# One decoder step on one core: the output projection in three f32r products, attention operands staged in DRAM, the bias rows made early

## What was changed

The output projection takes high and low parts of the mixed rows and of w_out, as f32r, in three products; ScalarE makes the high parts, VectorE the rows' low parts, and GpSimd the weights' low parts, in the first tile. To make room, most queries, the keys and the values are stored to DRAM at the end of the first stage and are loaded per tile from there. The bias rows are multiplied before the first feature block, stored right behind the first two weight loads on the same DMA queue and read back after the loop of weight loads. The stores of the updated state are now awaited in the first stage.

```diff
                 for u in range(2):
                     load_w(0, u, D_Q + u * P)
+                sp.wait_ge(S("brow"), 1)
+                sp.dma_start(bias_d, bm(brow[0:AH], P)).then_inc(S("bias_out"), 16)
                 with sp.Fori(1, FT_DN // 2) as n:
                     for u in range(2):
                         load_w(n, u, D_Q + (2 * n + u) * P)
+                sp.wait_ge(S("bias_out"), 16)
+                (four loads of biasS from bias_d)
...
+                sp.dma_start(v_d, vt).then_inc(S("kept"), 16)
+                sp.dma_start(k_d, kf).then_inc(S("kept"), 16)
+                sp.dma_start(q_d[:, 0], qf[0]).then_inc(S("kept"), 16)
+                sp.dma_start(ksw_d, ksw).then_inc(S("kept"), 16)
...
-                sp.wait_ge(S("brow"), 1)
-                sp.dma_start(bias_d, bm(brow[0:AH], P)).then_inc(S("bias_out"), 16)
-                sp.wait_ge(S("bias_out"), 16)
-                (four loads of biasS from bias_d)
+                sp.dma_start(q_d[:, 1], qf[1]).then_inc(S("kept"), 16)
+                sp.dma_start(q_d[:, 2], qf[2]).then_inc(S("kept"), 16)
                 sp.wait_ge(S("S1"), 1)
                 for a in range(2):
-                    sp.dma_start(state_rows(O["state_S_sample"], a), S0[a * PR:(a + 1) * PR]).then_inc(L("states_out"), 16)
-                sp.wait_ge(S("o1"), 16 * 7)
+                    sp.dma_start(state_rows(O["state_S_sample"], a), S0[a * PR:(a + 1) * PR]).then_inc(S("o1"), 16)
+                sp.wait_ge(S("kept"), 16 * 6)
+                sp.wait_ge(S("o1"), 16 * 9)
...
-            sp.dma_start(qst, qf[:, :, bass.ds(rows, P)]).then_inc(S("att_in"), 16)
-            sp.dma_start(kst, kf[:, bass.ds(rows, 2 * P)]).then_inc(S("att_in"), 16)
-            sp.dma_start(kswst, ksw[:, bass.ds(rows, 2 * P)]).then_inc(S("att_in"), 16)
+            sp.dma_start(qst[:, 0:3], q_d[:, :, bass.ds(rows, P)]).then_inc(S("att_in"), 16)
+            sp.dma_start(qst[:, 3], q3[:, bass.ds(rows, P)]).then_inc(S("att_in"), 16)
+            sp.dma_start(kst, k_d[:, bass.ds(rows, 2 * P)]).then_inc(S("att_in"), 16)
+            sp.dma_start(kswst, ksw_d[:, bass.ds(rows, 2 * P)]).then_inc(S("att_in"), 16)
...
+                load_queries(sp, 0)
                 load_conv(sp, 0)
-                (two loads of halves of wout)
+                for i, k in enumerate(ORDER):
+                    sp.dma_start(staged[i], I["w_out"][0, k * P:(k + 1) * P, :]).then_inc(S(f"wout{k}"), 16)
+                load_values(sp, 0)
...
+                    if first:
+                        for i, k in enumerate(ORDER):
+                            g.wait_ge(S("woutH"), i + 1)
+                            g.tensor_tensor(woutL[:, k], staged[i], woutH[:, k].bitcast(F32), ALU.subtract).then_inc(S("woutL"), 1)
...
+                def low_first(t):
+                    v.wait_ge(S("mixA"), t + 1)
+                    V.tensor_tensor(mixL[:, 0:4], bank(4)..., mixH[:, 0:4].bitcast(F32), ALU.subtract).then_inc(S("mixAL"), 1)
+                def low_second(t):
+                    v.wait_ge(S("mixB"), t + 1)
+                    V.tensor_tensor(mixL[:, 4:8], bank(4)..., mixH[:, 4:8].bitcast(F32), ALU.subtract).then_inc(S("mixBL"), 1)
...
-                def project(R, src, k0, k1, first=0, halves=(0, 1)):
+                def project(k0, k1, first=0):
                     for k in range(k0, k1):
-                        for n in halves:
-                            mm = T.matmul(bank(2 + n)[0:R], src[:, k, :], wout[:, k, n * 512:(n + 1) * 512], start=(k == first), stop=(k == (first - 1) % KD))
+                        for i, (x, w) in enumerate(((mixH, woutH), (mixL, woutH), (mixH, woutL))):
+                            for n in range(2):
+                                mm = T.matmul(bank(2 + n), x[:, k, :], w[:, k, n * 512:(n + 1) * 512],
+                                              start=(k == first and i == 0), stop=(k == (first - 1) % KD and i == 2))
```

More of the change, by code:

```diff
@@ L193, in program @@
         gbd_d = dram("gbd_d", 2, DEC, NH)
+        q_d = dram("q_d", P, 3, TOK)
+        k_d = dram("k_d", P, P + TOK)
+        ksw_d = dram("ksw_d", P, P + TOK)
+        v_d = dram("v_d", P, NT + 2, P)
         cst = mem.take(C_END)
@@ L215, in program @@
         gb = mem.take(NT + 1, 16)
[L216 to L220, removed]
+        q3 = mem.take(TOK)
+        qdec = mem.take(4, DEC)
         mixD = mem.take(KD, DEC)
@@ L262, in program @@
         cwrow = mem.take(P)
-        szt = mem.take(2, 512)
         ydT = mem.take(FT_DN, DEC)
+        kf = mem.take(P + TOK)
+        ksw = mem.take(P + TOK)
+        vt = mem.take(NT + 2, P)
+        q_room = mem.take(4 * D)
+        qf = [q_room[:, f * TOK:(f + 1) * TOK] for f in range(3)] + [q3]
+        S0 = mem.take(HH, HD)
+        szt = S0.rearrange("p d e -> p (d e)")[:, 0:2 * 512].rearrange("p (u c) -> p u c", u=2)
         xp = mem.take(2, XP + 1)
@@ L339, in _ @@
                         load_w(n, u, D_Q + (2 * n + u) * P)
+                sp.wait_ge(S("bias_out"), 16)
+                skew = bias_d.rearrange("h p m -> h (p m)")[:, P - 1:P - 1 + P * (3 * P - 1)].rearrange("h (p m) -> p h m", m=3 * P - 1)
+                for g in range(2):
+                    for a in range(2):
+                        sp.dma_start(biasS[:, 4 * g + 2 * a:4 * g + 2 * a + 2], skew[:, 4 * g + a:4 * g + a + 3:2, 0:2 * P]).then_inc(L("biasS"), 16)
                 sp.dma_start(kc, I["cache_k"][0].rearrange("b t h d -> t b (h d)")).then_inc(L("kc"), 16)
-                sp.dma_start(relb[0:32, :], I["rel_bias"]).then_inc(L("kc"), 16)
                 sp.dma_start(sinkN, I["att_sink"][0].partition_broadcast(P)).then_inc(L("kc"), 16)
@@ L539, in chain @@
                     v.wait_ge(S("dve_decode"), tick[0])
-                chain(nc.vector.memset(relb[32:33, :], -BIG))
-                v.wait_ge(L("kc"), 16 * (3 + DEC))
-                nc.vector.tensor_copy(relr[0:33], bm(relb[0:33], DEC)).then_inc(S("relr"), 1)
+                v.wait_ge(L("kc"), 16 * (2 + DEC))
+                v.wait_ge(S("small"), 48)
+                v.wait_ge(S("relb"), 1)
+                nc.vector.tensor_copy(relr[0:33], bm(relb[0:33], DEC))
                 nc.vector.tensor_copy(sinkB.rearrange("p (g a f) -> p g a f", g=2, a=2), sinkN.rearrange("p (g f a) -> p g a f", g=2, a=2))
@@ L773, in _ @@
                 project(4, 0)
-                pe.wait_ge(S("small"), 32)
+                pe.wait_ge(S("small"), 48)
+                pe.wait_ge(S("relb"), 1)
+                pe.wait_ge(S("cst"), 16)
                 pe.wait_ge(S("tok_out1"), 4)
@@ L778, in _ @@
                     nc.tensor.transpose(bank(6)[:, 24 * f:24 * f + 24], strow[0:24, f * P:(f + 1) * P], ident[0:24, 0:24])
-                nc.tensor.transpose(bank(7)[:, 0:48], cwrow[0:48, :], ident[0:48, 0:48]).then_inc(S("st_psum"), 1)
+                nc.tensor.transpose(bank(7)[:, 0:48], cwrow[0:48, :], ident[0:48, 0:48])
+                nc.tensor.matmul(bank(7)[0:AH, P:4 * P], relb[0:33, :], cst[0:33, C_HOT:C_HOT + 3 * P], start=True, stop=True).then_inc(S("st_psum"), 1)
                 pe.wait_ge(S("hnL0"), 5)
@@ L861, in cached_keys, with state_products @@
                     mm.then_inc(S("kcT_ps"), 1)
-                def bias_rows():
+                def state_products():
                     pe.wait_ge(S("kcT"), 1)
-                    pe.wait_ge(S("relr"), 1)
-                    nc.tensor.matmul(bank(6)[0:AH, 0:3 * P], relb[0:33, :], cst[0:33, C_HOT:C_HOT + 3 * P], start=True, stop=True).then_inc(S("bias_ps"), 1)
-                def state_products():
                     pe.wait_ge(S("kqS"), 1)
@@ L889, in program @@
         own.close()
-        mem = room("mix", WORDS - ALL - MIX, until_mixed)
-        wout = mem.take(KD, D)
+        PROJ = 2 * KD * D + 2 * KD * P
+        parts = room("projection_parts", PROJ, until_mixed, F32R)
+        woutH, woutL = parts.take(KD, D), parts.take(KD, D)
+        mixH, mixL = parts.take(KD, P), parts.take(KD, P)
+        mem = room("mix", WORDS - ALL - MIX - PROJ, until_mixed)
         wr = mem.take(KD, NG + NE)
@@ L922, in program @@
         sq = mem.take(2 * NH * HD)
-        r_, vn, vn2, tmp, tmpk, o_, osq, gz, og = (mem.take(NH, HD) for _ in range(9))
+        r_, tmp, tmpk = (mem.take(NH, HD) for _ in range(3))
+        pairs = [mem.take(2, NH, HD) for _ in range(3)]
+        vn, vn2, o_, osq, gz, og = (x[:, i] for x in pairs for i in range(2))
         Sst = mem.take(4, HD)
@@ L926, in program @@
         xT2 = mem.take(KD, P)
+        staged = [x.rearrange("p a h d -> p (a h d)") for x in pairs] + [x.rearrange("p a q -> p (a q)") for x in pT] + [hh_, xs2, xT2.rearrange("p k c -> p (k c)")]
+        ORDER = (4, 5, 6, 7, 0, 1, 2, 3)
         ss16, m16, r16 = mem.take(16), mem.take(16), mem.take(16)
@@ L1033, in _ @@
                 g.memset(qblk, 0.0).then_inc(S("qblk0"), 1)
+                g.memset(mixH.bitcast(F32), 0.0).then_inc(S("mix0"), 1)
```

(85 more changed lines are left out.)

55 lines of the change are left out of this document (31 added, 24 removed).

## The computation

```python
hn = rmsnorm(h, norm_mix)
aq, ak, av, dq, dk, dv, db, da, dz = jnp.split(hn @ w_in, IN_OFFSETS, axis=-1)
o_att = attn_prompt(aq, ak, av, rel_bias, att_sink)      # window 128, bias by distance
o_dn, conv_new, S_new = gated_deltanet(dq, dk, dv, db, da, dz, conv_prev, S0, conv_w, ...)
h = h + jnp.concatenate([o_att, o_dn], axis=-1) @ w_out  # (1032 x 1024) @ (1024 x 1024)
h = h + hier_moe(rmsnorm(h, norm_ffn), ...)              # 32 experts, top 2
h = h + (p @ w_pp) * jax.nn.sigmoid(rmsnorm(h, norm_ple) @ w_pg)
```

## The kernel as it stood

| | before |
|---|---|
| median of 3 runs | 1308.56 us (1307.52 to 1314.72) |
| profiled execution, its own time | 1312.34 us |
| span of its records | 1310.5 us |
| TensorE, matmul busy | 1211.2 us, 92% |
| VectorE busy | 761.4 us, 58% |
| ScalarE busy | 580.9 us, 44% |
| GpSimd busy | 196.0 us, 15% |
| mean granted TensorE clock | 0.969 |

### Profiler output for the unedited kernel

How to read it: one execution, slowest core, us unless ns; L and a number is a source line. 1 busy time by engine, 2 the same in 40 slices (tenths; PEclk the granted TensorE clock), 3 DMA queues, 4 the chain that set the end, 5 groups by cost and what they waited for, 6 DMA issues and landing times. The chain is left out here.

```text
span 1310.5 us, 23308 instructions
## 1 busy us (share of the span) xinstructions
PE 1211.2 (92%) x8623; PEld 913.4 (70%) x8623; DVE 761.4 (58%) x1366; ACT 580.9 (44%) x1048; POOL 196.0 (15%) x270
## 2 busy tenths in 40 slices
PE   5999999994899999999999868799999999999996
PEld 4568999994566776767767635567776667656885
DVE  2323555451746648658567328577777677765564
ACT  3322223420433443444344312677777677774332
POOL 1000000001011211211112000222332223210110
PEclk9999999997998999999999988899999999999999
DMA  6212325325520320311302129489999999962651
GB/s 211 83 54 66 97 84 150 101 62 104 179 71 2 101 84 16 100 52 48 100 7 77 49 68 384 167 303 364 379 362 383 367 378 365 356 238 99 222 180 65
DMA packets 92075, 215.51 MB, mean 164 GB/s; under 512 B 14955, under 2 KB 57659, under 8 KB 79086
## 3 DMA queue, kind: packets, MB, share of 16 engines
q1 hardware_dynamic: 74206, 171.91, 38.1%
q10 hardware_dynamic: 8320, 26.07, 5.4%
q0 software_dynamic: 9504, 16.93, 3.4%
HBM read 183.33 MB, written 45.68 MB: 175 GB/s over the span
## 5 line engine op out<-in xcount | busy, mean ns | idle before, releaser
L1829 DVE SCALAR_TENSOR_TENSOR expert_parts<-expert_weights,lasting,expert_parts 128x512 fp32r<-128x512 f32 x264 | 181.7, 747 | 47.1 <-ACT expert_parts L1821 30.3
L795 PE MATMUL psum<-split_parts 128*128 128x344 f32 x1224 | 196.6, 321 | 0.0
L1773 PE MATMUL psum<-expert_parts,row_parts 128*128 128x512 f32 x792 | 192.5, 399 | 4.2 <-DVE row_parts L1802 3.8
L795 PEld LDWEIGHTS psum<-split_parts 128*128 128x128 f32 x1224 | 193.8, 188 | 1.1 <-issue 0.6
L1821 ACT ACTIVATE expert_parts<-expert_weights,lasting 128x512 fp32r<-128x512 f32 x264 | 173.1, 713 | 29.0 <-DMA expert_weights<-in_w_up 16.4
L1773 PEld LDWEIGHTS psum<-expert_parts,row_parts 128*128 128x128 f32 x792 | 148.5, 191 | 35.8 <-DVE row_parts L1802 4.0
L1791 PE MATMUL psum<-expert_weights,experts 128*128 128x512 f32 x264 | 119.2, 594 | 3.6 <-DMA expert_weights<-in_w_down 2.5
L1445 PE MATMUL psum<-mix 128*128 128x512 f32 x256 | 121.1, 618 | 0.7 <-ACT mix L1311 0.7
L1496 PEld LDWEIGHTS psum<-mix 64*64 64x64 f32 x2560 | 85.4, 135 | 41.8 <-issue 41.5
L1496 PE MATMUL psum<-mix 64*64 64x64 f32 x2560 | 96.4, 222 | 14.6 <-DVE mix L1148 8.6
L1006 POOL TENSOR_TENSOR mix<-mix,lasting 128x8 f32<-128x8 f32 (+2 forms) x33 | 44.0, 1343 | 318.1 <-DVE mix L1104 243.3
(11 more groups left out here) (393 smaller groups left out, 1745.3 us busy)
## 6 DMA issues: line engine op xcount, KB each, us to landing
expert_weights<-in_w_gate SPq DMA_DIRECT2D x33, 1024.0 KB, 10.2
expert_weights<-in_w_up SPq DMA_DIRECT2D x33, 1024.0 KB, 22.0
expert_weights<-in_w_down SPq DMA_DIRECT2D x33, 1024.0 KB, 15.5
project<-in_w_in SPq DMA_DIRECT2D x18, 512.0 KB, 5.0
expert_weights<-ye_d SPq DMA_DIRECT2D x16, 512.0 KB, 5.8
conv_out_d<-project ACTq DMA_DIRECT2D x12, 512.0 KB, 3.1
mix<-conv_out_d SPq DMA_DIRECT2D x8, 768.0 KB, 7.5
until_mixed<-in_x_prompt SPq DMA_DIRECT2D x8, 512.0 KB, 4.9
```

What stands on the lines that cost most here:

```text
L795: mm = nc.tensor.matmul(thirds(u)[:, b], w[:, u, k, :], x[:, k, b * TB:(b + 1) * TB], start=(i == 0 and k == 0), stop=(i == 2 and k == KD ...
L1773: mm = nc.tensor.matmul(bank(2 + s.v), x[s.v][:, k, :], w[:, k], start=(k == 0 and i == 0), stop=(k == KD - 1 and i == 2))
L1829: mm = nc.vector.scalar_tensor_tensor(wguL[:, k].rearrange("p (i n) -> p i n", i=2), wgu[s.u][:, :, k], g_ffn[:, k:k + 1], wguH[:, k].bitc ...
```

## Expected

The first stage's end was taken as DMA-bound, the mixing loop as partly waiting for VectorE. Terms: -13.5 (stage end) + 16 (delayed weights) - 13 (loop and tail) + 2 (first tile) = -8.5 us, so 1300 us, range 1283 to 1311 us.

## On the chip

The edit cost 0.97% of the run time.

The kernel became about 1% slower, clear of the noise: 1321.13 us median (1319.96 to 1324.99) against 1310.28 us (1307.52 to 1314.72, four runs, three of them those above), a ratio of 1.0097 with a 95% interval of 1.0073 to 1.0121. The profiled execution is the slowest of the four: it took 1324.99 us with a span of 1323.2 us and a mean granted clock of 0.952 (before: 0.969). Ratios leave out executions over 1.5% above the fastest of their kernel, of which only one kernel further down has any: four products with the store on the other queue (1311.76 and 1313.04 us).

The account below looks back on a forecast made before the run.

Parts of the forecast that it names:

- the first tile: First tile of mixing: pays some 2 us for loads its scores now await and for splitting w_out.
- the tail: Tail of mixing, after the seven turns: the f32r projection gains about 2 us.
- The loop's gain: Mixing loop: only the two 3.70 us pieces pay, 1.6 us a turn, 11 us in seven turns.
- the queue keeps order: Third feature block: its weight loads queue behind the bias store, landing near 141 us; TensorE loses about 16 us.
- The end of the first stage: Stop before the second stage: with the bias made early, 13.5 us less.
- the forecast stall: Third feature block: TensorE loses about 16 us waiting for weights behind the bias store.
- the sign: Whole kernel: faster than before, chance 0.58; same 0.33, slower 0.09.
- 1284 us were forecast for that: Whole kernel, if the queue doesn't delay the third block's weights: about 1284 us.
- The rival that named 1317 us: Delayed weights hold ScalarE and VectorE too; TensorE loses 28 us, loop gains little: 1317 us; chance of slower 0.09.

## Looking back

### Why the prediction was wrong

The prediction said that making the bias rows early would empty the stop at the end of the first stage (13.5 us), that the same store would hold up the weights of the third feature block (16 us), that the f32r projection would gain 1.6 us in each of seven turns and 2 us in the tail, and that the first tile would pay 2 us: 1300 us. Measured were 1321.1 us, slower than before by about 1%.

**Two steps failed.** The loop's gain was worked out at full clock and taken for all seven turns: 11 us forecast, 1.3 us in the profile. And the first tile was put at 2 us, without GpSimd's subtractions and without a term for the clock: it took 8.6 us more. The rest of the sum held within a few us.

**The main cause of the outcome** is the place of the bias store. SyncE waits for the bias rows and then issues a store of some 35 us ahead of the loads for the third block, which before went out some 10 us earlier; TensorE waits 16.5 us. With the store on ScalarE's queue, and those loads ahead of it, the kernel took 1304.3 us; with the store on the same queue but behind those loads it took 1307.2 us. Either way TensorE's wait is gone and the kernel is a little faster than before (ratios 0.995 and 0.997, both intervals below 1).

This step was right in kind and size, but not in its reason, "the queue keeps order". By the sizes and rates, about half of the load passed the store on the same queue between 120 and 124 us, and the rest came only when the store was done. A load that met the store on the other queue fared the same: it took 21.8 us in place of 4.9 us, and half of its bytes waited for the store's end. So what held the loads is a share of the DMA engines that the store keeps busy from either queue, and the loads go free if they are issued ahead of it.

The Trainium skill, DMA: Bandwidth & Descriptors, section Queues, rings and completion order, says that all queues share the same 16 DMA engines, which take turns between them. The Trainium skill, DMA: Bandwidth & Descriptors, section Why a DMA increments its semaphore by 16 and not by 1, says that a copy is spread over the largest number of engines, up to 16, that divides the outer dimension of both its sides, so over 8 for 8 partitions. The trace agrees on the engines: while this store of 8 partitions ran alone, at the end of the first stage before the change, the DMA engines' share was 0.44, where 8 of 16 without a pause would be 0.5. No taking of turns shows in it: with the store on the other queue, from 131 to 134 us, the engines moved 48 GB/s, the store's own rate, though by the sizes half a load was still due.

**The end of the first stage** was right: 14.7 us less, against 13.5 us.

**The first tile was mis-sized**: 8.6 us more, where 2 us were forecast. Some 3 us come from the scores' wait for keys that now come from DRAM; that is read from the rows, and no run took it out. GpSimd is a term that the sum lacked: while it subtracts the low parts of the weights, several VectorE operations on SBUF take 1.6 to 2.4 us where they took 0.1 to 0.7 us, and VectorE's chain sets this tile's pace. With the subtractions left out four of them took 1.22 us together in place of 7.94 us and the second level of the inversion ended 6.5 us sooner. Of what that freed, a lower TensorE clock behind it took back all but 2.4 us, so the clock is a term of its own here: TensorE's mean granted clock in the first tile was 0.91 before the change, 0.82 after it, and 0.78 with the store moved either way.

The Trainium skill, SBUF — State Buffer, section SBUF: two separate sides, says that VectorE and GpSimd contend for one pair of ports, which one instruction holds to its end while the other waits. The trace agrees: each subtraction takes about 2.5 us, and the operations held up end at about its end, while transposes (0.45 us) and operations that read PSUM (0.45 us) are not slowed.

**The loop was right per turn and wrong in sum.** A turn at full clock went from 51.34 to 49.97 us, 1.37 us, near the 1.6 us forecast, and for the reason given: eight matmuls less ahead of the first level left it at 49.96 us, eight less around the fourth took it to 48.15 us. But seven turns gained 1.3 us in place of 11 us, since they lost 12.8 us to low clock in this profile where the kernel before lost 4.6 us. In the profiles of the other kernels with three products (the store moved in two ways, the subtractions left out) the seven turns gained 6.3, 1.3 and 4.8 us.

**The rest**: the feature blocks and what stands ahead of them took 3.7 us more than the forecast stall (among it a multiplication of 0.8 us moved in front and about 1.4 us of low clock behind the wait). The tail gained 0.4 us in place of 2 us; its second half now waits 1.4 us for the rows' low part, where it waited 0.7 us for the rows before.

Thus the sign was lost on two terms, 9.7 us in the loop and 6.6 us in the first tile. Had they been right, the kernel would have come out near 1305 us. The same two terms failed where the weights aren't delayed: 1284 us were forecast for that, and with the store on ScalarE's queue the kernel took 1304.3 us, as the first tile took 12.3 us more and the loop gained 6.3 us.

The rival that named 1317 us came nearest, in part by luck: TensorE lost 16.5 us and not 28 us at the third block, and about 1.4 us to low clock behind it. Its own terms (13.5 us less, 28 and 2 us more) come to 1325 us, so it had left the loop and the tail some 8 us, a figure that it doesn't give. That the loop gains little it had right, but gave no reason.

**What stays open** is what lets the clock fall in the loop. The loops of all kernels with the f32r projection lost 5.8 to 12.9 us to it in their profiles, where the one profile of the kernel before lost 4.6 us. The mean granted clock of their timed executions was 0.941 to 0.969 (0.950 to 0.960 in the two with three products and no wait at the third block), against 0.963 to 0.975 before. So the lower clock of these kernels isn't chance alone; but that is the clock of the whole execution, of which the first tile is a part, and for the loop alone it isn't shown. It isn't TensorE's idling ahead of the first two levels: with that filled by a fourth product turns 5.8 us longer remained, two in seven. It also goes with a spread of these kernels' times: with four products and the store on the other queue from 1291.9 us (clock 0.969) to 1313.0 us (0.952).

### What to carry to other kernels

Before a slow DMA is moved to where it is hidden, look at what its queue has to issue next there, and when that is due: behind loads that are needed a block later it costs nothing, ahead of them its whole length less their slack. Another queue doesn't free a load that meets it: one took 21.8 us in place of 4.9 us, and only a block's slack covered that. Work moved to an idle GpSimd isn't free while VectorE sets the pace, even for operations of one element per partition. And a gain per turn that was read at full clock is worth what the clock leaves of it: give it its own term, from turns at either level.

### What the runs showed that was not expected

- GpSimd's subtraction of 128x1024 elements held a VectorE operation of 64x1 elements for 1.80 us (alone: 0.11 us).
- TensorE's clock fell to 1.2 GHz in the middle of work: ahead of the full falls in the f32r kernels' loops it had run the narrow products at a turn's end (36 to 128 columns), with no wait longer than 0.28 us. Such a fall mostly makes a turn 5.8 to 6.9 us longer. The same products end each turn of the kernel before, in whose profile the clock stayed at 2.4 GHz there, so they alone don't explain it.
- Half of a load passed a store that had been issued ahead of it on the same queue, and the other half waited for that store from either queue.
- Without the wait at the third block the first tile took longer: 69.1 and 69.3 us with the store moved, against 65.4 us. With one of them the second stage started 14.7 us sooner than before the change, and the first tile gave back 12.5 us of that. The rows show where: from 348 to 358 us, with TensorE busy 9.6 of 10 us, the granted clock was 0.54 and 0.55 in these two, and the first 24 products took 7.5 and 7.6 us in place of 5.7 us.
